# A hybrid encoder layer on one core: another order of the work in the sample loop, and of two columns behind it

**Profile.** How to read it: one execution, slowest core, us unless ns; L and a number is a source line. 1 busy time by engine, 2 the same in 40 slices (tenths; PEclk the granted TensorE clock), 3 DMA queues, 4 the chain that set the end, 5 groups by cost and what they waited for, 6 DMA issues and landing times.

```text
span 1024.5 us, 14705 instructions
## 1 busy us (share of the span) xinstructions
PE 916.8 (89%) x5119; PEld 772.0 (75%) x5119; DVE 575.0 (56%) x775; ACT 537.5 (52%) x732; POOL 126.8 (12%) x225
## 2 busy tenths in 40 slices
PE   5999999979999899899999963899999999993698
PEld 4788999745588778789987853688888777772586
DVE  4566236423234434433343551799999889894852
ACT  5302321589566646622232241688888788783431
POOL 3455600122200000000000012000000000002500
PEclk9999999989999999999999986999999999997699
DMA  8025891000256445263320068899999999997411
GB/s 290 12 83 159 252 280 42 2 0 1 71 179 182 120 137 184 88 202 88 111 90 4 7 240 341 311 354 394 391 394 392 391 392 392 393 390 266 140 52 51
DMA packets 121786, 201.49 MB, mean 197 GB/s; under 512 B 6686, under 2 KB 44222, under 8 KB 121744
## 3 DMA queue, kind: packets, MB, share of 16 engines
q1 hardware_dynamic: 113104, 170.84, 48.0%
q0 software_dynamic: 8640, 30.09, 8.6%
HBM read 173.60 MB, written 27.30 MB: 196 GB/s over the span
## 4 chain that ended last, share of the span: by engine, by line
PE 63%; DVE 9%; DMA 8%; ACT 7%; SPq 6%; issue 6%; POOL 2%; DVEq 0%; ACTq 0%; POOLq 0%
PE bank L432 18%; PE bank L433 17%; PE bank L434 17%; SPq L378 5%; DMA raw<-in_w_exp_down 5%; DVE wlo L402 2%; PE bank L1777 2%; PE bank L1667 2%; PE bank L1843 1%; PE bank L1807 1%; DVE sums L1356 1%; DMA x<-in_x_prompt 1%; POOL moe_rows L748 1%; ACT whi L398 1%; PE bank L1820 1%
## 5 line engine op out<-in xcount | busy, mean ns | idle before, releaser
L402 DVE TENSOR_TENSOR wlo<-raw,whi 128x1024 fp32r<-128x1024 f32 (+1 forms) x266 | 312.2, 1190 | 149.5 <-ACT whi L398 139.3
L398 ACT ACTIVATE whi<-raw 128x1024 fp32r<-128x1024 f32 (+1 forms) x266 | 272.6, 1033 | 172.4 <-PE bank L434 137.8
L432 PE MATMUL bank<-hh,whi 128*128 128x320 f32 x448 | 142.7, 319 | 1.4 <-DVE al L1146 1.4
L433 PE MATMUL bank<-hh,wlo 128*128 128x320 f32 x448 | 140.7, 314 | 0.0
L434 PE MATMUL bank<-hl,whi 128*128 128x320 f32 x448 | 140.2, 313 | 0.0
L432 PE MATMUL bank<-whi,hh 128*128 128x512 f32 x280 | 113.8, 406 | 9.3 <-DVE hl L1146 7.0
L432 PE MATMUL bank<-whi,xh 128*128 128x512 f32 x256 | 103.9, 406 | 9.7 <-DVE xl L1146 5.6
L434 PE MATMUL bank<-wlo,hh 128*128 128x512 f32 x280 | 111.0, 396 | 0.0
L433 PE MATMUL bank<-whi,hl 128*128 128x512 f32 x280 | 110.9, 396 | 0.0
L434 PE MATMUL bank<-wlo,xh 128*128 128x512 f32 x256 | 101.3, 396 | 0.0
L433 PE MATMUL bank<-whi,xl 128*128 128x512 f32 x256 | 101.2, 395 | 0.0
(11 more groups left out here) (261 smaller groups left out, 1412.3 us busy)
## 6 DMA issues: line engine op xcount, KB each, us to landing
raw<-in_w_exp_gate SPq DMA_DIRECT2D x64, 512.0 KB, 11.2
raw<-in_w_exp_up SPq DMA_DIRECT2D x64, 512.0 KB, 11.7
raw<-in_w_exp_down SPq DMA_DIRECT2D x64, 512.0 KB, 12.4
raw<-in_w_in SPq DMA_DIRECT2D x40, 512.0 KB, 6.4
moe_rows<-zero POOLq DMA_DIRECT2D x16, 512.0 KB, 13.1
kc<-in_cache_k SPq DMA_DIRECT2D x16, 512.0 KB, 3.6
vc<-in_cache_v SPq DMA_DIRECT2D x8, 1024.0 KB, 5.3
xe<-moe_rows SPq DMA_DIRECT2D x16, 512.0 KB, 10.8
```

The lines of the kernel that those rows point to most:

```text
L398: nc.scalar.activation(part(whi[:, u.slot], short), part(raws[u.raw], short), ACT.Copy).then_inc(s_hi, 1)
L402: nc.vector.tensor_tensor(out=part(wlo[:, u.slot], short), in0=part(raws[u.raw], short), in1=part(whi[:, u.slot], short).bitcast(F32), op= ...
L432: pe.matmul(out, a_hi, b_hi, start=first, stop=False, skip_group_check=True)
L433: pe.matmul(out, a_lo, b_hi, start=False, stop=False, skip_group_check=True)
```

**Starting point.**

| what | us |
|---|---|
| median of three runs | 1023.14 |
| the profiled execution, its own time | 1026.18 |
| its span, first to last instruction | 1024.5 |
| PE busy in the span | 916.8 |
| DVE busy | 575.0 |
| ACT busy | 537.5 |
| sequences 1 to 7, from 291.07 to 427.35 | 136.28 |
| column 8 and 9, from 427.35 to 454.50 | 27.15 |

**Computes.**

```
def stick_breaking(q, k, v, q_pos, k_pos):
    z = jnp.einsum('bqhd,bkhd->bhqk', q, k) * (HEAD_DIM ** -0.5)
    mask = k_pos[None, :] < q_pos[:, None]
    log_keep = jnp.where(mask, jax.nn.log_sigmoid(-z), 0.0)
    after = lax.cumsum(log_keep, axis=3, reverse=True) - log_keep
    a = jnp.where(mask, jnp.exp(jax.nn.log_sigmoid(z) + after), 0.0)
    return jnp.einsum('bhqk,bkhd->bqhd', a, v)
...
    ya = attn_out.reshape(...) @ lw['w_attn_branch']
    yb = (cb * conv_y) @ lw['w_conv_branch']
    m = jax.nn.sigmoid(ga) * ya + jax.nn.sigmoid(gb) * yb
    x = x + m @ lw['w_out']
```

**Modification.** In the loop's sequence, and likewise in the written-out sequences:

- PE turns the weights of sample b-1 behind gate half 1, no longer between gate half 0 and the second key half. The values of sample b-1 move from before the scores to between the two branch halves, and the turning of the outputs from there to behind branch half 1.
- ACT makes the second key copy and the second gate before it copies the turned weights. Its gate waits for one product of the column before instead of both.
- DVE makes the low parts of the next column's weights between its two key copies, from the sequence after the one in which it did so before: the end of a sequence no longer holds them. `outputs_out` stands between the two `gated`.

Behind the loop, columns 8 and 9 are mixed: branch half 0 of column 8 (prompt rows only) no longer waits for the sample part, and gate half 0 of column 9 goes before branch half 1 of column 8. ACT makes the high parts of columns 10 and 11 behind the two gates of column 9; DVE handles each half of column 8 for itself.

```
 ACT  gate(c, h)
-                    act.wait_ge(s_br, 2 * number(c))
+                    act.wait_ge(s_br, 2 * number(c) - 1 + h)
 ACT  sequence(b, c, par)
                 gate(c, 0)
+                keys_out(b, 1)
+                gate(c, 1)
                 if not is_zero(b):
                     weights_out(b - 1, 1 - par)
-                keys_out(b, 1)
-                gate(c, 1)
                 logs(b, par)
 ACT  behind the loop
             gate(8, 0)
+            gate(8, 1)
             weights_out(B - 1, 1)
-            gate(8, 1)
...
-            split_hi(act, gate_unit(10))
-            split_hi(act, gate_unit(10).plus(1), True)
...
-            block_gates(9)
+            gate(9, 0)
+            gate(9, 1)
+            for c in (10, 11):
+                split_hi(act, gate_unit(c))
+                split_hi(act, gate_unit(c).plus(1), True)
 DVE  sequence(b, c, par)
                 keys_out(b, 0)
+                if not is_zero(b):
+                    split_lo(dve, gate_unit(later(c, 1)))
+                    split_lo(dve, gate_unit(later(c, 1)).plus(1), True)
                 keys_out(b, 1)
-                if not is_zero(b):
-                    outputs_out(b - 1, 1 - par)
                 for h in range(2):
                     gated(c, h, m[:, bass.ds(number(c), 1), half_rows(h)].rearrange("p o t -> p (o t)"))
+                    if h == 0 and not is_zero(b):
+                        outputs_out(b - 1, 1 - par)
                 softplus(b, par)
                 if not is_zero(b):
                     keep(b - 1, 1 - par)
-                split_lo(dve, gate_unit(later(c, 2)))
-                split_lo(dve, gate_unit(later(c, 2)).plus(1), True)
 DVE  behind the loop
-            merged_block(8)
+            split_lo(dve, gate_unit(9))
+            split_lo(dve, gate_unit(9).plus(1), True)
+            gated(8, 0, mt[:, half_rows(0)])
+            outputs_out(B - 1, 1)
+            merged_half(8, 0)
+            keep(B - 1, 1)
+            dve.wait_ge(s_ah, HP + 1)
+            tt(al[:, :, TP:T], af[:, :, :], ah[:, :, TP:T].bitcast(F32), ALU.subtract).then_inc(s_al, 1)
+            gated(8, 1, mt[:, half_rows(1)])
+            merged_half(8, 1)
+            split_lo(dve, gate_unit(10))
+            split_lo(dve, gate_unit(10).plus(1), True)
             merged_block(9)
 DVE  one half of a merged column, taken out of merged(c)
+            def merged_half(c, h):
+                dve.wait_ge(s_br, 2 * number(c) + h + 1)
+                out = m[:, bass.ds(number(c) - KD, 1), half_rows(h)].rearrange("p o t -> p (o t)")
+                tt(out, out, mt[:, half_rows(h)], ALU.add).then_inc(s_m, 1)
 PE  sequence(b, c, par)
...
                 keys(b, 1)
                 gate_half(c, 1)
                 if not is_zero(b):
-                    sample_values(b - 1, 1 - par)
+                    weights_rows(b - 1, 1 - par)
                 scores_of(b, par)
                 branch_half(c, 0, ch, cl)
                 if not is_zero(b):
+                    sample_values(b - 1, 1 - par)
+                branch_half(c, 1, ch, cl)
+                if not is_zero(b):
                     outputs_rows(b - 1, 1 - par)
-                branch_half(c, 1, ch, cl)
 PE  behind the loop
             gate_half(8, 0)
+            gate_half(8, 1)
             weights_rows(B - 1, 1)
-            gate_half(8, 1)
+            branch_half(8, 0, ah, al)
             sample_values(B - 1, 1)
             outputs_rows(B - 1, 1)
+            gate_half(9, 0)
             pe.wait_ge(s_al, HP + 1)
-            branch(8, ah, al)
-            gate_half(9, 0)
+            branch_half(8, 1, ah, al)
             gate_half(9, 1)
             branch(9, ah, al)
```

More of the change, by code:

```diff
@@ L1414, in _ @@
                 sequence(2 * i + 1, (i, 1), 1)
[L1415 to L1418, removed]
+            def merged_half(c, h):
+                dve.wait_ge(s_br, 2 * number(c) + h + 1)
+                out = m[:, bass.ds(number(c) - KD, 1), half_rows(h)].rearrange("p o t -> p (o t)")
+                tt(out, out, mt[:, half_rows(h)], ALU.add).then_inc(s_m, 1)
             def merged(c):
-                if not (isinstance(c, int) and c == KD):
-                    dve.wait_ge(s_m, 2 * number(c) - 2 * KD)
+                dve.wait_ge(s_m, 2 * number(c) - 2 * KD)
                 for h in range(2):
@@ L1426, in merged @@
                 for h in range(2):
-                    dve.wait_ge(s_br, 2 * number(c) + h + 1)
-                    out = m[:, bass.ds(number(c) - KD, 1), half_rows(h)].rearrange("p o t -> p (o t)")
-                    tt(out, out, mt[:, half_rows(h)], ALU.add).then_inc(s_m, 1)
+                    merged_half(c, h)
             def merged_block(c):
@@ L1892, in sequence @@
             def sequence(b, c, par):
+                if not is_zero(b):
+                    keys(b, 0)
+                gate_half(c, 0)
                 if is_zero(b):
-                    gate_half(c, 0)
                     keys(b, 0)
[L1896 to L1899, removed]
                 keys(b, 1)
```

**Effect.** The edit saved 1.6% of the run time.

The changed kernel took 1006.44 us (median of 1005.76 to 1007.71, four runs) beside 1023.42 us for the kernel before: a ratio of 0.9838, with a 95% interval of 0.9821 to 0.9855. That is 17.0 us, where 18.2 were forecast (1004.9 us, range 999.5 to 1013.0).

The account below looks back on a forecast made before the run. PE bounds the kernel (63% of the span), waiting on late DVE and ACT. Sequences 2 to 7 win 16.4 us, sequence 1 1.2, columns 8 and 9 0.6: 18.2 off 1023.14 gives 1004.9 us, range 999.5 to 1013.

Parts of the forecast that it names:

- The handover: DVE's chain to the second key half loses low parts (1.75 us) and logarithm wait (0.21); sequences take 17.00 us, not 18.45.
- X: Start of a sequence's first key half on PE; the second key half was forecast to move from X + 7.54 to X + 5.58.
- unknown cost: New neighbourhoods of unlike matmuls on PE may cost 0.1 us each, nothing to 2 us in all; taken as zero.
- The clock: Full clock forecast for every loop sequence, with one wait of 1.1 us left at the second key half.
- nothing of the turned weights: Part of the full-clock argument: the remaining 1.1 us key wait no longer has the turned weights beside it.
- The size of the clock's term: Five of sequences 2 to 7 had fallen, 1.53 us each; bounds were nothing lost or five falls, 7.7 us.
- Columns 8 and 9: Behind the loop: two waits (0.94, 1.95 us) go, two new ones (0.9, 1.5) come; 26.6 us, 0.6 won.
- Not more than 0.21 is won: Limit on the gain from values between scores and X: DVE's wait for ACT's logarithm ahead of the softplus.
- third rival: The key wait at the second key half vanishes: 15.9 us a sequence, 997 us; chance 3%.
- The second: Rival: clock falls twice a sequence, at the key wait and from turned weights through scores; 21.4 us, 1026.3 us; chance 3%.
- given back later: Rival: the experts' weights stream under DMA, so the gain stops at that stage: 1023 us; chance 2%.
- signs of being wrong: Key transpositions over 1.1 us, a wait at scores or values, or a later stage longer by the loop's loss.

Follow-up runs that it names:

- lo_alone: Kernel before with only DVE's low parts moved between its two key copies, PE and ACT as before: 1007.63 us, ratio 0.9833.
- half_back: Changed kernel with only the long one of DVE's two low parts back at the end of the sequence: 1019.49 us, ratio 0.9965.
- lo_back: Changed kernel with both of DVE's low parts put back to the end of the sequence: 1028.47 us, ratio 1.0052.
- all_fixes: soft_first, plus column 10's gate high and low parts made ahead of column 9's gates (ACT) and before column 8's second half (DVE): 1000.33 us, ratio 0.9766.
- lo_copy_first: lo_alone with DVE's first key copy put ahead of the next queries: 1007.47 us, ratio 0.9825.
- soft_first: Changed kernel with two DVE swaps, softplus ahead of the second product and first key copy ahead of the next queries: 1001.17 us, ratio 0.9788.

**Why the prediction was right.**

- *The handover.* Right. Its wait was forecast near 0.9 as the profile counts it, and is 0.84; the second key half starts at X + 5.40 where 5.58 was said. The turned outputs now stand between branch half 1 and X, so the last product starts at X + 0.21 and not 0.32, and the softplus starts 0.40 behind it where its whole 0.49 had been counted. From there to the next X it is 11.65 us, not 11.42: that is the "unknown cost" of new neighbourhoods, about 0.1 us each, which was taken as zero (branch half 0 takes 1.95 us with the values behind it, 1.86 before; the turned outputs 0.11 ahead of the keys, 0.02 before). That a sequence is 17.04 us so near the 17.00 is in part luck: the two errors nearly cancel.
- *The clock.* Right for the loop: no fall in 14 sequences. lo_alone, half_back and lo_back show that the place of DVE's low parts decides it. That "nothing of the turned weights" stands beside the wait was not needed: in lo_alone they do, and nothing falls. Taken as the prediction takes it, the rule of the Trainium skill on micro-idles ("TensorE: Matmul & The Clock Gate", section "A second HAM failure mode: psum-queue depth-cycling") would have had falls from the 0.84 us that stayed. No trace shows one. In the kernel before, half_back and lo_back the swing between the levels that it speaks of is there, behind waits of 1.83 to 2.58 us.
- *The size of the clock's term.* Here the sum was off in two ways. Five falls, 7.7 us, were read from one execution; another one had four. Counted against the second profile, the loop and columns 8 and 9 win (134.85 + 27.17) - (119.06 + 26.39) = 16.6 us, against the first 18.0. And one fall, taken at nothing in the sum, comes back in the output product: 1.56 us, in both profiles of the changed kernel and in neither of the kernel before. Either could account for the missing 1.2 us. Which did stays open: the parts that differ between executions of one kernel are as large (1.59 us ahead of the loop, 1.8 behind the output product), and the interval of the measured gain, 14.8 to 18.3 us, holds the 18.2.
- *Columns 8 and 9.* Right: 0.76 us won (0.6 forecast), with the two new waits at the forecast places (0.65 and 1.43; 0.7 and 1.4). all_fixes takes the second away and shows its cause. What was not seen: the old order's wait of 1.95 us could cost the clock in column 8 as well. It did in lo_alone and in lo_copy_first, not in the two profiles of the kernel before.
- *Values and turned weights.* "Not more than 0.21 is won" held for this change. But it was not said what the move makes possible: once the softplus no longer stands behind the last product, the values between scores and X give it a whole microsecond of lead. That, with the key copy forward, is soft_first, which nearly reaches the third rival's 15.9 us a sequence by an edit.
- *The rivals.* None came as it was written. The second (two falls a sequence) had no trace for it. Of the fourth, "given back later", a small part came in another way: not by DMA in the experts' stage but by PE's clock in the output product, 1.56 us. A later stage longer by what the loop lost was one of the signs of being wrong; this one is longer by a tenth of it.

**What to carry to other kernels.**

Where two engines hand a loop's work to each other, add up the chain from one to the other link by link until it closes with the start that the trace shows (here 7.54 us); an edit is worth the links that it takes out, and no more than the time until the next engine is late. A wait costs twice when it also takes TensorE's clock along: shorten the idle time between its long runs first, count the falls in more than one execution before a sum rests on them, and look for falls in the stages behind the edit too: a wait that the edit leaves alone may cost the clock only afterwards. And look in an in-order queue for work that is ready and stands behind work that is not: the largest gain left here was a product in front of a softplus, and the next queries in front of a key copy.

**What the runs showed of the hardware.**

- The clock's falls are not certain at one idle time: 3 of 7 sequences at 1.88 to 1.97 us, 9 of 12 at 0.40 + 1.83, 6 of 7 at 2.48 to 2.58. A fall cost 1.5 to 1.6 us in the loop, and 1.5 to 2.7 in column 8 (28.69 and 29.89 us against 27.15).
- One and the same wait may cost the clock in one kernel and not in another. Behind the wait of 2.15 us in the output product the clock fell in all six profiles whose loop had kept it (13.01 to 13.15 us from there to the turning of `h`), and in none of the four whose loop had falls (11.52 to 11.55). Behind the wait of 1.95 us in column 8 it fell in the two with a full-clock loop, and not in the two without. Why is not shown.
- The part ahead of sequence 1 took 289.09 to 291.35 us in the ten profiles; that alone is 0.2% of the whole. From the turning of `h` in the output product to the end it was 460.9 to 464.2 us, with no order by kernel: two executions of the changed kernel differ by 1.8.
